# Value and memory panels as 4 contraction blocks by 512 columns in a hybrid decoder layer

### Which function is being tuned?

```python
xn = rmsnorm(x, g_mix)
proj = xn @ w_in            # 1024 x (3*512 + 3*512 + 256 + 32 + 8 + 512 + 3*1024)
(b_a, c_a, h_a, q, k, v, qi, ki, wi, qm, gate_logits) = split(proj)
y_a = (b_a * causal_dwconv(c_a * h_a, conv_a_w)) @ w_a_out
q, k = rmsnorm per head of 64
y_b = dsa_attention(q, k, v, qi, ki, wi) @ w_b_out    # top 128 keys by indexer score, ALiBi, softmax
memn = rmsnorm(mem, g_mem)
km, vm = split(memn @ w_mem_kv, 2)                    # 256 x 512 each
qm, km = rmsnorm per head of 128
y_m = softmax(qm km^T * 128**-0.5) vm @ w_m_out
gates = sigmoid(gate_logits)
merged = gates[0] * y_a + gates[1] * y_b + gates[2] * y_m
x = x + merged @ w_o
gate, val = split(causal_dwconv(rmsnorm(x, g_ffn) @ w_up, conv_f_w), 2)
out = x + (silu(gate) * val) @ w_down                 # hidden width 2816
```

### Which lines change?

The two value panels and the two panels each of memory keys and memory values held all 8 blocks of the contraction by 256 columns. Now each holds 4 blocks of the contraction by 512 columns. A token block runs over both panels in one stretch and fills one bank with its 512 columns, where a bank held two token blocks by 256 columns; a matmul has 512 moving columns instead of 256, and there are half as many. ScalarE copies a value block with one instruction of 512 columns instead of two of 256. The norm chain, transposes and copy of the memory keys go by token block. All products of a pair stand behind both panels' split steps, so the split of panel h,0 stands ahead of the memory value products instead of between them; the other splits keep their places. Apart from the layout, the turn of the first merged half comes one product sooner (behind wa,1 instead of wy,1).

```diff
@@ plan
         if kind in ("v", "km", "vm"):
-            for t in range(TB if kind == "v" else MB):
-                if (kind, i, t) == ("v", 0, 2):
+
+            for t in range(TB if kind == "v" else MB) if i == 1 else ():
+                if (kind, t) == ("v", 1):
                     add(("norm", TB + 1), ("norm", TB + 2))
-                product("product", (kind, i, t // 2), t % 2)
-                for _ in range(2 if (kind, i) == ("v", 0) else 1):
-                    add(*(indexer or rounds)[:1])
-                    del (indexer or rounds)[:1]
-            if kind == "km":
-                chain(("km", i, 0))
+                for part in range(2):
+                    product("product", (kind, t), part)
+                    for _ in range(2 if kind == "v" and t < 2 else 1):
+                        add(*(indexer or rounds)[:1])
+                        del (indexer or rounds)[:1]
+                if kind == "km":
+                    chain(("km", t))
...
         elif kind in ("wa", "wm", "wy"):
             product("product", (kind, i), 0)
             if kind == "wm":
-                later(2 - i, ("turn", ("mg", i)))
+                later(1, ("turn", ("mg", i)))
@@ panel_columns
-    if kind in ("k", "v"):
+    if kind == "k":
         return "w_in", 0, KD, base_in[kind] + i * COLS, COLS
+    if kind == "v":
+        return "w_in", 4 * i, 4, base_in[kind], AW
...
     if kind in ("km", "vm"):
-        return "w_mem_kv", 0, KD, (AW if kind == "vm" else 0) + i * COLS, COLS
+        return "w_mem_kv", 4 * i, 4, AW if kind == "vm" else 0, AW
@@ completes
-        if kind in ("k", "v", "km", "vm"):
+        if kind == "k":
             return {(kind, key[1]): key}
+        if kind in ("v", "km", "vm"):
+            return {(kind, 0): True, (kind, 1): key}
@@ ScalarE, after a product
                 elif kind in ("v", "vm"):
-                    half, t = key[1], key[2]
+                    blk = key[1]
+                    norm = blk + (TB + 1 if kind == "vm" else 0)
                     act.wait_ge(bank_ready, n + 1)
-                    for i in range(2):
-                        blk = 2 * t + i
-                        act.wait_ge(n_rstd, blk + 1 + (TB + 1 if kind == "vm" else 0))
-                        act.activation((v if kind == "v" else vm)[:, blk, half * COLS:(half + 1) * COLS],
-                                       ps[:, i * COLS:(i + 1) * COLS], ACT.Copy,
-                                       scale=rstd(blk + (TB + 1 if kind == "vm" else 0)))\
-                            .then_inc(v_step if i == 0 else bank_read["act"], 1)
+                    act.wait_ge(n_rstd, norm + 1)
+                    act.activation((v if kind == "v" else vm)[:, blk, :], ps[:, :], ACT.Copy, scale=rstd(norm))\
+                       .then_inc(bank_read["act"], 1)
@@ TensorE, do_product
-                if kind in ("k", "v", "km", "vm"):
+                if kind == "k":
...
+                elif kind in ("v", "km", "vm"):
+                    t, p = key[1], panel_at[kind, part]
+                    src = (xn_hi, xn_lo) if kind == "v" else (memn_hi, memn_lo)
+                    w = split_panel(p)
+                    for k in range(4):
+                        at = 4 * part + k
+                        if k % 2 == 0:
+                            wait_piece(pe, p, k // 2)
+                        if kind == "km":
+                            pe.wait_ge(feat_lo, KD * 4 + at + 1)
+                        last = product(ps[:, :], [h[:, at, t * P:(t + 1) * P] for h in src], [h[:, k, :] for h in w],
+                                       at == 0, at == KD - 1)
+                    bank_done, panel_end = part == 1, t == (TB if kind == "v" else MB) - 1
@@ TensorE, do_turn
-                if kind in ("k", "km"):
+                if kind == "km":
+                    c = chain_of[key]
+                    wait_bank_read(pe, use_of[key])
+                    last = transposes(tb, P, [qn[:, c % 2, i * P:(i + 1) * P] for i in range(4)])
+                elif kind == "k":
```

More of the change, by code:

```diff
@@ L337, in hybrid_layer @@
     chain_of = {key: n for n, key in enumerate(CHAINS)}
-    squares_upto = lambda c: sum(2 if CHAINS[i][0] in ("k", "km") else 1 for i in range(c + 1))
+    squares_upto = lambda c: sum(2 if CHAINS[i][0] == "k" else 1 for i in range(c + 1))
     def count(readers, who, upto):
@@ L449, in hybrid_layer @@
         qi_done, qi_hi, ki_scaled, ki_hi = sem("qi_tok_done"), sem("qi_hi"), sem("ki_scaled"), sem("ki_hi")
-        v_step = sem("value_block_read")
         s_ready = sem("score_ready")
@@ L544, in chain_blocks @@
                 return [TB]
-            first = 2 * key[2] + (TB + 1 if key[0] == "km" else 0)
-            return [first, first + 1]
+            if key[0] == "km":
+                return [TB + 1 + key[1]]
+            return [2 * key[2], 2 * key[2] + 1]
         dn_at = lambda half: rl[0:OWN, half, :]
@@ L568, in load_panel @@
                 elif place[p] == N_RAW:
-                    sp.wait_ge(bank_ready, use_of["v", 1, 1] + 1)
+                    sp.wait_ge(bank_ready, use_of["v", TB - 1] + 1)
                 elif place[p] == N_RAW + 1:
@@ L577, in load_panel @@
                 elif place[p] == N_RAW + 5:
-                    sp.wait_ge(bank_ready, use_of["vm", 1, 0] + 1)
+                    sp.wait_ge(bank_ready, use_of["vm", MB - 1] + 1)
                 elif place[p] > N_RAW + 1:
@@ L759, in after_turn @@
                 tb = t_bank[n % 2]
-                if kind in ("k", "km"):
+                if kind == "k":
                     half, t = key[1], key[2]
                     act.wait_ge(turn_ready, n + 1)
-                    act.activation((kT if kind == "k" else kmT)[:, 2 * half:2 * half + 2, 2 * t * P:2 * t * P + 2 * P],
+                    act.activation(kT[:, 2 * half:2 * half + 2, 2 * t * P:2 * t * P + 2 * P],
                                    tb[:, :].rearrange("p (c t) -> p c t", c=2), ACT.Copy, scale=col(gain[kind]))\
                        .then_inc(turn_read["act"], 1)
+                elif kind == "km":
+                    act.wait_ge(turn_ready, n + 1)
+                    act.activation(kmT[:, :, key[1] * P:(key[1] + 1) * P], four(tb[:, :], P), ACT.Copy,
+                                   scale=col(gain[kind])).then_inc(turn_read["act"], 1)
                 elif kind in ("q", "qm"):
@@ L813, in _ @@
                     if g == 5:
-                        act.wait_ge(bank_ready, use_of["v", 1, 1] + 1)
+                        act.wait_ge(bank_ready, use_of["v", TB - 1] + 1)
                     for k in ks:
@@ L1288, in do_product @@
                 bank_done = True
-                if kind in ("k", "v", "km", "vm"):
+                if kind == "k":
                     half, t = key[1], 2 * key[2] + part
                     p = panel_at[kind, half]
-                    src = (xn_hi, xn_lo) if kind in ("k", "v") else (memn_hi, memn_lo)
-                    feats = 4 if kind in ("km", "vm") else min(t, 2)
                     w = split_panel(p)
@@ L1299, in do_product @@
                             wait_piece(pe, p, k // 4)
-                        if kind in ("k", "km") and half == 0:
-                            pe.wait_ge(feat_lo, KD * feats + k + 1)
+                        if half == 0:
+                            pe.wait_ge(feat_lo, KD * min(t, 2) + k + 1)
                         last = product(ps[:, part * COLS:(part + 1) * COLS],
-                                       [h[:, k, t * P:(t + 1) * P] for h in src], [h[:, k, :] for h in w], k == 0,
+                                       [h[:, k, t * P:(t + 1) * P] for h in (xn_hi, xn_lo)], [h[:, k, :] for h in w], k == 0,
                                        k == KD - 1)
-                    blocks_in = TB if kind in ("k", "v") else MB
-                    bank_done, panel_end = part == 1, t == blocks_in - 1
+                    bank_done, panel_end = part == 1, t == TB - 1
+                elif kind in ("v", "km", "vm"):
[11 more added lines that the diff above has]
+                    bank_done, panel_end = part == 1, t == (TB if kind == "v" else MB) - 1
                 elif kind == "ki":
@@ L1426, in _ @@
                         ps = score_bank(IH + u)
-                        wait_turn_read(pe, turn_of["km", h // 2, 0])
+                        wait_turn_read(pe, turn_of["km", MB - 1])
                         for i in range(2):
@@ L1442, in _ @@
                         wait_turn_read(pe, turn_of["p", u])
-                        wait_bank_read(pe, use_of["vm", h // 2, 0])
+                        wait_bank_read(pe, use_of["vm", MB - 1])
                         if u == LAST_S + 1:
```

### Where does the old version spend its time?

How to read it: one execution, slowest core, us unless ns; L and a number is a source line. 1 busy time by engine, 2 the same in 40 slices (tenths; PEclk the granted TensorE clock), 3 DMA queues, 4 the chain that set the end, 5 groups by cost and what they waited for, 6 DMA issues and landing times.

```text
span 311.6 us, 5181 instructions; the slowest of 8 cores (307.7 to 311.6 us)
## 1 busy us (share of the span) xinstructions
PE 284.1 (91%) x1970; PEld 215.5 (69%) x1970; DVE 236.3 (76%) x441; ACT 169.4 (54%) x287; POOL 25.9 (8%) x37
## 2 busy tenths in 40 slices
PE   0669999999999999999769999979999999999994
PEld 0569995799946996355436755646999887777731
DVE  1465798697689999999979788998576778766333
ACT  3467994885187136777289787653354335331001
POOL 2002752051001020000000000000000000000000
PEclk9999999999999999999997999999999999999999
DMA  6999979984038961999967999999999999999911
GB/s 157 243 296 326 309 281 303 312 302 143 0 135 300 290 223 45 344 326 308 348 247 259 304 321 327 341 349 337 341 337 339 336 328 349 331 336 343 341 61 34
DMA packets 13272, 85.29 MB, mean 274 GB/s; under 512 B 1532, under 2 KB 1660, under 8 KB 3904
## 3 DMA queue, kind: packets, MB, share of 16 engines
q1 hardware_dynamic: 12760, 83.83, 81.7%
q0 software_dynamic: 272, 1.05, 1.1%
q10 hardware_dynamic: 216, 0.09, 0.1%
HBM read 84.70 MB, written 0.26 MB: 273 GB/s over the span
## 4 chain that ended last, share of the span: by engine, by line
issue 38%; PE 36%; DVE 17%; DMA 4%; ACT 3%; SPq 1%; POOL 0%; POOLq 0%; ACTq 0%; DVEq 0%
PE bank L1177 6%; DVE wlo L1045 6%; PE bank L1179 6%; PE bank L1178 6%; PE bank L1499 6%; PE bank L1224 4%; DMA raw<-panel 4%; DVE work L1087 2%; ACT whi L848 2%; DVE m L1086 1%; PE bank L1250 1%; PE bank L1246 1%; PE bank L1251 1%; DVE taps L1148 1%; PE bank L1196 1%
## 5 line engine op out<-in xcount | busy, mean ns | idle before, releaser
L1045 DVE TENSOR_TENSOR wlo<-raw,whi 128x1024 fp32r<-128x1024 f32 (+1 forms) x96 | 110.9, 1200 | 18.1 <-ACT whi L848 17.6
L848 ACT ACTIVATE whi<-raw 128x1024 fp32r<-128x1024 f32 (+1 forms) x96 | 94.3, 1035 | 8.2 <-DMA raw<-panel 4.1
L1224 PE MATMUL bank<-x_t,raw 128*128 128x66 f32 x352 | 54.9, 251 | 0.2 <-DVE xo_lo L976 0.2
L1224 PEld LDWEIGHTS bank<-x_t,raw 128*128 128x128 f32 x352 | 51.9, 190 | 0.7 <-issue 0.7
L1177 PE MATMUL bank<-whi,xn_hi 128*128 128x256 f32 x128 | 38.5, 301 | 13.5 <-DVE wlo L1036 10.8
L1178 PE MATMUL bank<-whi,xn_lo 128*128 128x256 f32 x128 | 38.0, 297 | 0.0
L1179 PE MATMUL bank<-wlo,xn_hi 128*128 128x256 f32 x128 | 38.0, 297 | 0.0
L1177 PEld LDWEIGHTS bank<-whi,xn_hi 128*128 128x128 f32 x128 | 26.3, 205 | 14.4 <-issue 10.2
L1177 PE MATMUL bank<-whi,xo_hi 128*68 128x512 f32 (+2 forms) x96 | 35.6, 375 | 0.0
L1179 PE MATMUL bank<-wlo,xo_hi 128*68 128x512 f32 (+2 forms) x96 | 34.7, 364 | 0.0
L1178 PE MATMUL bank<-whi,xo_lo 128*68 128x512 f32 (+2 forms) x96 | 34.6, 364 | 0.0
(11 more groups left out here) (205 smaller groups left out, 506.2 us busy)
## 6 DMA issues: line engine op xcount, KB each, us to landing
raw<-panel SPq DMA_DIRECT2D x71, 1024.0 KB, 10.9
raw<-panel SPq DMA_DIRECT2D x4, 512.0 KB, 10.8
x_tok<-x SPq DMA_DIRECT2D x4, 512.0 KB, 17.6
raw<-panel SPq DMA_DIRECT2D x2, 592.0 KB, 21.7
x_feat<-x_features SPq DMA_DIRECT2D x1, 1024.0 KB, 16.0
mem_feat<-mem_features SPq DMA_DIRECT2D x1, 1024.0 KB, 10.6
mem_tok<-mem POOLq DMA_DIRECT2D x1, 1024.0 KB, 15.9
x_feat<-x_features SPq DMA_DIRECT2D x2, 256.0 KB, 5.6
```

Source lines behind the costliest of these rows:

```text
L848: act.activation(whi[split_at[p] % N_SPLIT][:, sl], raw[place[p]][:, sl], ACT.Copy)\
L1045: dve.tensor_tensor(wlo[at][:, sl], raw[place[p]][:, sl], whi[at][:, sl], ALU.subtract)\
L1224: return pe.matmul(ps[:, c * UPR:(c + 1) * UPR], w[:, k, c * P:(c + 1) * P], x2_t[:, k, :], start=start, stop=stop)
```

### What were the times without the change?

| | |
|---|---|
| median of 3 runs | 312.33 us (311.9 to 315.57) |
| the profiled execution's own time | 313.36 us |
| its span, slowest core | 311.6 us (cores 307.7 to 311.6) |
| TensorE busy | 284.1 us, 91% |
| VectorE busy | 236.3 us, 76% |
| ScalarE busy | 169.4 us, 54% |
| moved by the transfers | 85.29 MB, 274 GB/s over the span |
| chain that ended last | issue 38%, PE 36%, DVE 17%, DMA 4%, ACT 3% |

### What was predicted before the run?

TensorE was taken to bound the value, query and memory products. Terms of 0.6 and 1.2 us, up to 0.6 more, less some taken back by transfers, turned 312.3 into 310.8 us, range 308.3 to 313.2.

### Faster or slower?

Change in run time: -0.53%.

| | before | after |
|---|---|---|
| median | 312.43 us (20 runs) | 310.85 us (20 runs) |
| ratio | | 0.9947, 95% interval 0.9931 to 0.9964 |
| the profiled execution's own time | 313.36 us | 311.67 us |
| its span | 311.6 us | 309.8 us (cores 304.6 to 309.8) |
| TensorE busy, matmuls | 284.1 us, 1970 | 283.0 us, 1778 |

The kernel is faster by 0.5%, 1.1 to 2.2 us. TensorE issues 192 matmuls fewer and is busy only 1.1 us less.

The account below looks back on a forecast made before the run.

Parts of the forecast that it names:

- the wider matmuls: Value and memory products: half as many matmuls, 0.006 us saved per pair; 0.6 us for value, another 0.6 us for memory.
- the sooner turn: Merged half ahead of w_o: its low part moves some 3 us up, keeping 1.2 us of TensorE's 1.95 us stand.
- Matmuls priced by columns: TensorE's stream costs by columns, not by matmul: 256 columns 0.118 us each, 512 every 0.23 us; halving the count gives little.
- ScalarE's copies called slack: Value stage: ScalarE's fewer copies have slack, so no gain was counted for them.
- The memory part: Memory products: their 0.6 us mostly doesn't reach VectorE, busy behind the top-k rounds; up to 0.6 us more if it does.
- the earlier split of panel h,0: Ahead of the last top-k rounds: same VectorE sum; if VectorE stalls there, 2 to 3 us later, 314.5 us.
- some loss to the transfers: Transfers, without a gap from about 170 us on, may take back some of the gain; no size given.
- the two terms: 0.6 us from the value products and 1.2 us from the merged turn ahead of w_o.

### Why was the prediction right in the time, and where its steps missed?

The time came out as forecast, 310.85 us against 310.8, a ratio of 0.9947 (0.9931 to 0.9964) to the kernel before. The mechanism of the wider matmuls was right, but its term was twice too large. The mechanism of the sooner turn was wrong: of 1.2 us 0.37 came. Gains of ScalarE's copies, of a vanished wait and of the clock were not in the sum.

**The main cause.** The stages that the change touches are 0.97 us shorter on every core, by distances between marks on the same core. The new layout gives 0.60 us of that: 0.30 us by the wider matmuls of the value stage, 0.15 us since ScalarE copies a value block at once and turns to the memory features sooner, and 0.15 us by a wait of VectorE that vanished. The sooner turn gives 0.37 us. With either part alone the same lengths came out, and they add up. That is somewhat less than the 1.1 to 2.2 us that were measured.

**What else may be in the time.** The sooner turn also breaks up a stand of TensorE behind which its clock fell to half on some cores, at 1.6 us each. In profiles of kernels with the old turn that was so on 5 of 24 cores, though on none of the 8 of the kernel before itself, with the new turn on 0 of 40. Taken together it is an estimate of 5/24 x 1.6 = 0.3 us per core on average; none of the five was the slowest core of its run, which sets the time. So stages and clock give 1.0 to 1.3 us, and the rest stays open. A larger term was not resolved: a fall of the clock late in the attention part costs 1.6 us, and in all eight profiles the slowest core had such a fall. It stood on 3 of 8 cores both before and after, but on 2 to 7 of 8 in the other six profiles; no run shows whether the change moves that share.

**Matmuls priced by columns: right.** The forecast said that halving the number of matmuls gives almost nothing. 48 matmuls of 256 columns took 5.68 us and 24 of 512 columns 5.60 us. The Trainium skill, in "TensorE: Matmul & The Clock Gate", section "Back-to-back issue gap", gives for an isolated warm matmul a gap of columns through 2.4 GHz plus 2.5 ns. By it two matmuls of 256 would cost 2.5 ns more than one of 512, an estimate from that page. The trace agrees on a small difference, 3.3 ns per pair (5.68/24 against 5.60/24 us), and not on the gaps themselves: matmuls start every 118 and 233 ns here, where the same formula gives 109 and 216 ns.

**The size of that term: missed.** The forecast priced a matmul of 512 columns at 0.23 us, read from two starts 0.22 us apart in products with 68 stationary columns, and came to 0.6 us for the value products, 0.15 us per bank. With 128 stationary columns a matmul of 512 starts every 0.233 us, a bank gives 0.08 us, and the value stage gave 0.30 us.

**ScalarE's copies called slack: missed.** The forecast gave nothing for ScalarE's fewer copies. One copy of 512 columns takes 0.69 us, two of 256 took 0.84 us. Behind the last value copy ScalarE makes the memory features' high part, and VectorE stands idle for that. So the 0.15 us is on the path: the distance from last value copy to VectorE's memory features fell from 1.34 to 1.19 us.

**The memory part: half right.** The forecast said that the memory products' saving mostly doesn't reach VectorE, with up to 0.6 us if it did, and that the earlier split of panel h,0 costs nothing. From the memory features to the first biased score VectorE needs 36.85 us in every kernel, whatever TensorE saves there, and the earlier split changes nothing in it. But the saving isn't lost. TensorE is ahead of VectorE afterwards, ScalarE's high parts follow TensorE, and VectorE's wait for one of them vanishes (34.45 to 34.30 us). With the value panels changed alone that wait grew instead, to 34.61 us. So the memory panels are worth 0.30 us against the value panels alone, and this stretch 0.15 us against the kernel before.

**The sooner turn: the term that missed most.** The forecast saw TensorE stand 1.95 us ahead of w_o and kept 1.2 us of it, as if TensorE set the pace there. Only 0.37 us was kept; with the turn moved alone, the stretch from the first merge to the first transposed row of the feed-forward input fell from 25.20 to 24.83 us. From the first merge to the residual sum it is VectorE that works with hardly a gap, in 23.61 us before and 23.53 us after, and TensorE's stand mostly moved, to 0.93 us for the merged row and 0.41 us for the residual sum. Some 0.1 us of the gain lies in that part. The other 0.27 us lies behind the residual sum: before, TensorE was still at w_o when the sum was ready and began to transpose it 0.44 us later; now it is there first and begins 0.15 us later. So before the change TensorE set the pace at that end, and there the sooner turn helped most. Two runs bear out VectorE's part. With one low piece given to GpSimd VectorE came through 0.77 us later, and the stretch grew by 0.76 us. With most of one low piece left out it had 1.0 us less to do, and the stretch shrank by 0.61 us, whereupon VectorE waited for TensorE.

**The fall of the clock: not seen.** In the kernel before the profile showed no fall ahead of w_o on any of its 8 cores, and the forecast spoke of none. In a profile of the kernel with the new layout and the old turn, two cores had TensorE at a granted clock of 0.50 right behind the stand, and took 26.8 instead of 25.2 us from the first merge to the first transposed row. With the new turn the one stand of 1.95 us has become two of 0.93 and 0.41 us, and no core showed the fall. In the timed runs no core of 536 with the old turn kept its full clock throughout, and 33 of 368 with the new turn did; with the turn alone moved it was 5 of 80, against 0 of 240 of the kernel before timed beside it.

**The sum, and what stays open.** The forecast added 0.6 and 1.2 us, allowed for some loss to the transfers, and took 1.5 us off. There was no such loss in the feed-forward part: all lengths from the first transposed row of its input to the end are equal. The stages give 0.97 us, where the two terms had 1.8. How much the clock adds on the slowest core was not isolated: the turn alone was measured at 1.0001 (0.9975 to 1.0027), which excludes more than 0.8 us, the layout alone at 0.9981 (0.9954 to 1.0008), and the whole change a second time at 0.9939 (0.9905 to 0.9973). The median over the cores of the time to the last key copy ahead of the values was 54.08 us before and 52.34 us after. It ranged from 52.3 to 54.8 us in four profiles of kernels that are the same up to there, so it can't be credited to the change. That the time was met within 0.1 us is partly chance: two terms together 1.1 us too large stood against small gains that were not seen and a part of the time that no stage shows.

### What carries over to other kernels?

Price a change of matmul shape by start-to-start distances of the very shape, stationary columns included, and multiply by banks: here 0.08 us each. When an engine stands idle, look first at whether the engine that it waits for has any gap up to the next point where they meet; if that one is packed, an earlier hand-over mostly moves the stand: here 1.95 us of it gave 0.37 us. Breaking up the stand also went with fewer falls of the clock. Where the change is smaller than the spread between cores (here 3.4 us by the last key copy), compare distances between marks on the same core, and check that the parts add up.

### What did the runs show of the hardware?

Here VectorE lost more than it saved when GpSimd took a piece of the same split: GpSimd needed 2.41 us for 128 x 1024, and VectorE's piece beside it 3.12 us instead of 1.2. The Trainium skill, "GPSIMD Engine Reference", section "8. Key points", says that GpSimd shares its SBUF interfaces with VectorE and that VectorE is about twice as fast for elementwise work. The trace agrees with the factor (2.41 us, beside a working VectorE, against 1.2 us for VectorE alone) and shows VectorE slowed beside it.

TensorE's granted clock fell from 1.00 to 0.50, from 2.4 to 1.2 GHz, once in the attention part on 59 of 64 profiled cores, at different times, in the two shown behind a window in which TensorE mostly waited. Here core 5 of the kernel after, then core 1 of it, in windows of time (us; busy times of TensorE, weight loads, VectorE, ScalarE, GpSimd; then granted clock, and share and GB/s of the transfers):

```profile
160.00:162.00 2.00, 0.44 (x4) 0.33 (x4) 1.93 (x6) 1.83 (x6) 0.00 (x0) 1.00 0.34 45
162.00:164.00 2.00, 1.86 (x9) 1.21 (x10) 2.00 (x3) 2.00 (x7) 0.00 (x0) 0.68 0.77 270
164.00:166.00 2.00, 2.00 (x6) 1.02 (x5) 1.77 (x5) 1.83 (x5) 0.00 (x0) 0.50 0.50 209
```

```profile
146.00:148.00 2.00, 0.45 (x5) 0.23 (x4) 1.84 (x6) 0.00 (x0) 0.00 (x0) 1.00 1.00 348
148.00:150.00 2.00, 1.84 (x14) 1.41 (x13) 1.97 (x4) 0.80 (x2) 0.00 (x0) 0.68 1.06 336
150.00:152.00 2.00, 2.00 (x6) 1.14 (x5) 1.97 (x4) 0.00 (x0) 0.00 (x0) 0.50 1.01 332
```

In each line the number behind the comma is TensorE's busy time in the window, and the third from the end is its granted clock. On core 5 TensorE had worked 0.44 of 2 us before its clock fell, and the stretch from the first memory score maximum (156.45 us) to the first merge took 34.07 us. On core 1 the fall came before that mark, while VectorE was packed (1.97 of 2 us): the stretch ahead of the mark was 34.31 us, as on core 5 with 34.30, and the one behind it only 32.49 us. Over all eight profiles it was the same: 37 cores whose fall in the attention part began behind 158 us took 34.0 to 34.1 us for the later stretch, and the 22 with a fall before 154 us and the 5 with none took 32.4 to 32.5 us. So one fall costs 0 or 1.6 us by where it lands. Behind the stand ahead of w_o, between the first merge and the first transposed row, it cost 1.6 us too: VectorE is packed there as well, but on such a core it had to wait 1.41 us for the second merged half, which comes from TensorE.
